# Forgetting mixer: planes of k and q turned per half gate panel, and both parts of the cumulated gate in one plane

### Which function is being tuned?

```python
def mixer_c(h, w_in, forget_bias, q_norm_g, k_norm_g, w_out):
    proj = h @ w_in
    q, k, v, gate, f_logit = split_cols(proj, [D_FOX, D_FOX, D_FOX, D_FOX, N_FOX_HEADS])   # 16 heads of 64
    q = rms_norm(q.reshape(b, t, N_FOX_HEADS, HEAD_DIM), q_norm_g) * (HEAD_DIM ** -0.5)
    k = rms_norm(k.reshape(b, t, N_FOX_HEADS, HEAD_DIM), k_norm_g)
    log_f = jax.nn.log_sigmoid(f_logit + forget_bias)
    cum = jnp.transpose(jnp.cumsum(log_f, axis=1), (0, 2, 1))
    for blk in range(t // Q_BLOCK):               # blocks of 128 queries
        s = q_blk @ k[:k_end].T + cum[:, :, q0:k_end, None] - cum[:, :, None, :k_end]
        prob = softmax(where(q_pos >= k_pos, s, -inf))
        outs.append(prob @ v[:k_end])
    o = concatenate(outs) * jax.nn.sigmoid(gate)
    return o @ w_out
```

### What does the change do?

The sixteen planes are turned in groups of 2, 2, 2, 2, 2, 3 and 3, one group behind each half gate panel (none behind the last), in place of 5, 5 and 6 behind whole panels; ScalarE and VectorE read each group between the two splits of the panel, or at the end of the panel. The high and low parts of the cumulated gate, which were two planes of 64 rows for each half of the partitions, become one plane: 32 rows of the high part and 32 of the low part. The selecting column has ones in two rows, is built by VectorE with two additions of parts of the identity, and one product per head adds both parts. The scores of a pair have four products per head in place of five.

```diff
-    cum_hi, cum_lo, sel = HID_LO[:, 20, :], HID_LO[:, 21, :], HID_LO[:, 18, 0:128]
+    cum_parts, sel = HID_LO[:, 20, :], HID_LO[:, 21, 0:64]
-    TURNS = [range(0, 5), range(5, 10), range(10, 16), range(0)]
+    TURNS = [(0, 1), (2, 3), (4, 5), (6, 7), (8, 9), (10, 11, 12), (13, 14, 15), ()]
...
-                [(sel[r, o:o + 1].to_broadcast([HD, 128]), cum_hi[r, 0:n]) for h, r, o in both],
-                [(sel[r, o:o + 1].to_broadcast([HD, 128]), cum_lo[r, 0:n]) for h, r, o in both]]
+                [(sel[r, o:o + 1].to_broadcast([HD, 128]), cum_parts[r, 0:n]) for h, r, o in both]]
...
             for s_ in range(2):
                 gate_piece(p, s_)
-            for f in TURNS[i]:
+                for f in TURNS[2 * i + s_]:
...
         for i in range(4):
             p = gate_panel(b, i)
-            for s_ in range(2):
-                ahead(hi, act, p, s_)
+            ahead(hi, act, p, 0)
+            placed(TURNS[2 * i])
+            ahead(hi, act, p, 1)
             act.wait_ge(S("panel_out"), P + 14 + i)
             for f in (2 * i, 2 * i + 1):
                 st.sig(nc.scalar.activation(gate[:, f, :], gate[:, f, :], ACT.Sigmoid))
-            for f in TURNS[i]:
-                act.wait_ge(S("fox_turned"), f + 1)
-                o, scale = (k_hi(f), vec("ckg", 0)) if f < DT else (q_hi[:, f - DT, :], qg)
-                nc.scalar.activation(o, PS[:, TURN_BANKS[f % 4], :], ACT.Copy, scale=scale).then_inc(S("fox_hi"), 1)
+            placed(TURNS[2 * i + 1])
             if i == 0:
                 act.wait_ge(S("fox_cum"), 1)
-                st.sig(nc.scalar.activation(sel, env["ident"], ACT.Copy))
-                for half in (slice(0, 64), slice(64, 128)):
-                    st.sig(nc.scalar.activation(cum_hi[half], cum[0:64], ACT.Copy, scale=-1.0))
+                for half in (slice(0, 32), slice(64, 96)):
+                    st.sig(nc.scalar.activation(cum_parts[half], cum[0:32], ACT.Copy, scale=-1.0))
...
+                for half in range(2):
+                    o = env["ident"][:, 64 * half:64 * half + 64]
+                    st.sig(tt(sel[:, 32 * half:32 * half + 32], o[:, 0:32], o[:, 32:64], ALU.add))
+            low(TURNS[2 * i])
             env["ahead"](env["split_lo"], dve, p, 1)
             dve.wait_ge(S("piece_done"), p.N + 2)
             for half in range(2):
                 o = tt(gate[:, 2 * i + half, :], bank(p.slot, half), env["RS"][:, 1, :], ALU.mult)
             o.then_inc(S("panel_out"), 1)
-            for f in TURNS[i]:
...
+            low(TURNS[2 * i + 1])
             if i == 0:
-                dve.wait_ge(S("fox_act"), 8)
-                for half in (slice(0, 64), slice(64, 128)):
-                    st.sig(stt(out=cum_lo[half], in0=cum[0:64], scalar=-1.0, in1=cum_hi[0:64].bitcast(F32), op0=ALU.mult, op1=ALU.subtract))
+                dve.wait_ge(S("fox_act"), 7)
+                for half in (slice(32, 64), slice(96, 128)):
+                    st.sig(stt(out=cum_parts[half], in0=cum[0:32], scalar=-1.0, in1=cum_parts[0:32].bitcast(F32), op0=ALU.mult, op1=ALU.subtract))
```

More of the change, by code:

```diff
@@ L1294, in products @@
         qs = slice(128 * t, 128 * t + 128)
-        both = [(2 * g + i, slice(HD * i, HD * i + HD), HD * i + 2 * g + i) for i in range(2)]
+        both = [(2 * g + i, slice(HD * i, HD * i + HD), 32 * i + 2 * g + i) for i in range(2)]
         return [[(q_hi[r, g, qs], k_hi(g)[r, 0:n]) for h, r, o in both],
@@ L1361, in pe @@
                 gate_piece(p, s_)
-            for f in TURNS[i]:
[L1363 to L1369, removed]
+                for f in TURNS[2 * i + s_]:
+                    pe.wait_ge(S("fox_scaled"), f // DT + 1)
+                    if f >= 4:
+                        pe.wait_ge(S("fox_lo"), f - 3)
+                    for t in range(TT):
+                        src = (k_tok, q_tok)[f // DT][:, t, 128 * (f % DT):128 * (f % DT) + 128]
+                        mm = pe.transpose(PS[:, TURN_BANKS[f % 4], 128 * t:128 * t + 128], src, env["ident"])
+                    mm.then_inc(S("fox_turned"), 1)
         pe.wait_ge(S("fox_lo"), 2 * DT)
-        pe.wait_ge(S("fox_dve"), 6)
+        pe.wait_ge(S("fox_dve"), 8)
         att["pe"](pe, b["unit"], P + 17)
@@ L1408, in act, with placed @@
         st.sig(nc.scalar.activation(tmp, tmp, ACT.Ln, bias=eps[:, 1:2]))
+        def placed(fs):
+            for f in fs:
+                act.wait_ge(S("fox_turned"), f + 1)
+                o, scale = (k_hi(f), vec("ckg", 0)) if f < DT else (q_hi[:, f - DT, :], qg)
+                nc.scalar.activation(o, PS[:, TURN_BANKS[f % 4], :], ACT.Copy, scale=scale).then_inc(S("fox_hi"), 1)
         for i in range(4):
             p = gate_panel(b, i)
-            for s_ in range(2):
-                ahead(hi, act, p, s_)
+            ahead(hi, act, p, 0)
+            placed(TURNS[2 * i])
+            ahead(hi, act, p, 1)
             act.wait_ge(S("panel_out"), P + 14 + i)
@@ L1467, in dve, with low @@
         nc.vector.tensor_scalar(logf, logf, vec("fb", 0), None, ALU.add).then_inc(S("panel_out"), 1)
+        def low(fs):
+            for f in fs:
+                dve.wait_ge(S("fox_hi"), f + 1)
+                o, hi, scale = (k_lo[:, f, :], k_hi(f), vec("ckg", 0)) if f < DT else (q_lo[:, f - DT, :], q_hi[:, f - DT, :], qg)
+                stt(out=o, in0=PS[:, TURN_BANKS[f % 4], :], scalar=scale, in1=hi.bitcast(F32),
+                    op0=ALU.mult, op1=ALU.subtract).then_inc(S("fox_lo"), 1)
         for i in range(4):
@@ L1480, in dve @@
             o.then_inc(S("panel_out"), 1)
-            for f in TURNS[i]:
[L1482 to L1485, removed]
+            low(TURNS[2 * i + 1])
             if i == 0:
-                dve.wait_ge(S("fox_act"), 8)
-                for half in (slice(0, 64), slice(64, 128)):
-                    st.sig(stt(out=cum_lo[half], in0=cum[0:64], scalar=-1.0, in1=cum_hi[0:64].bitcast(F32), op0=ALU.mult, op1=ALU.subtract))
-        dve.wait_ge(S("fox_act"), 14)
+                dve.wait_ge(S("fox_act"), 7)
+                for half in (slice(32, 64), slice(96, 128)):
+                    st.sig(stt(out=cum_parts[half], in0=cum[0:32], scalar=-1.0, in1=cum_parts[0:32].bitcast(F32), op0=ALU.mult, op1=ALU.subtract))
+        dve.wait_ge(S("fox_act"), 13)
         att["dve"](dve, b["unit"], b["mix"])
```

### What did one profiled run look like?

How to read it: one execution, slowest core, us unless ns; L and a number is a source line. 1 busy time by engine, 2 the same in 40 slices (tenths; PEclk the granted TensorE clock), 3 DMA queues, 4 the chain that set the end, 5 groups by cost and what they waited for, 6 DMA issues and landing times.

```text
span 3892.9 us, 55355 instructions
## 1 busy us (share of the span) xinstructions
PE 3633.6 (93%) x21624; PEld 3006.7 (77%) x21624; DVE 1940.5 (50%) x2768; ACT 1486.4 (38%) x2245; POOL 13.0 (0%) x32
## 2 busy tenths in 40 slices
PE   8999986799999999998999997988999979899998
PEld 6888765578887887986788886667888866687887
DVE  3442479654425443346444334446675344466763
ACT  3332431233323333345433234545343335454432
POOL 0000000000000000000000000000000000000000
PEclk9999996799999999999999998999999989999999
DMA  3223220022232333220132331012223310122332
GB/s 115 97 95 95 70 66 4 22 81 96 93 97 81 97 93 96 76 81 23 44 102 94 94 94 55 1 55 82 87 97 96 104 60 1 39 82 92 97 98 91
DMA packets 84102, 296.13 MB, mean 76 GB/s; under 512 B 9504, under 2 KB 9504, under 8 KB 83680
## 3 DMA queue, kind: packets, MB, share of 16 engines
q1 hardware_dynamic: 82512, 288.24, 23.4%
q0 software_dynamic: 1424, 5.51, 0.4%
HBM read 291.61 MB, written 2.10 MB: 75 GB/s over the span
## 4 chain that ended last, share of the span: by engine, by line
PE 87%; DVE 8%; ACT 3%; issue 2%; DMA 1%; SPq 0%; DVEq 0%; ACTq 0%
PE PS L253 22%; PE PS L244 21%; PE PS L245 21%; PE PS L834 3%; PE PS L854 3%; PE PS L330 2%; PE PS L333 2%; PE PS L331 2%; PE PS L364 2%; DVE WK L2253 2%; PE PS L843 2%; PE PS L1034 1%; PE PS L276 1%; PE PS L277 1%; ACT WHI L216 1%
## 5 line engine op out<-in xcount | busy, mean ns | idle before, releaser
L244 PE MATMUL PS<-WK_R,WHI 128*128 128x512 f32 (+1 forms) x3712 | 1444.0, 390 | 11.8 <-ACT WK_R L582 9.8
L245 PE MATMUL PS<-WK_R,WLO 128*128 128x512 f32 (+1 forms) x3712 | 1439.9, 389 | 0.0
L220 DVE TENSOR_TENSOR WLO<-RAW,WHI 128x1024 fp32r<-128x1024 f32 x563 | 689.3, 1225 | 1261.2 <-ACT WHI L216 1257.7
L216 ACT ACTIVATE WHI<-RAW 128x1024 fp32r<-128x1024 f32 x563 | 596.2, 1059 | 1046.7 <-PE PS L253 834.5
L244 PEld LDWEIGHTS PS<-WK_R,WHI 128*128 128x128 f32 x3712 | 698.6, 188 | 166.1 <-issue 17.8
L245 PEld LDWEIGHTS PS<-WK_R,WLO 128*128 128x128 f32 x3712 | 699.2, 188 | 141.2 <-issue 0.7
L253 PE MATMUL PS<-H_LO,WHI 128*128 128x512 f32 x2712 | 682.8, 392 | 4.5 <-DVE H_LO L437 4.2
L253 PEld LDWEIGHTS PS<-H_LO,WHI 128*128 128x128 f32 x2712 | 508.4, 188 | 119.4 <-DVE H_LO L437 16.3
L253 PE MATMUL PS<-HID_LO,WHI 128*128 128x512 f32 x1056 | 263.3, 390 | 0.0
L253 PEld LDWEIGHTS PS<-HID_LO,WHI 128*128 128x128 f32 x1056 | 198.0, 188 | 40.8
L1116 DVE SCALAR_TENSOR_TENSOR SC<-SC,VEC 128x511 f32<-128x511 f32 x176 | 132.2, 751 | 111.6 <-ACT SC L1083 99.7
(11 more groups left out here) (358 smaller groups left out, 3575.4 us busy)
## 6 DMA issues: line engine op xcount, KB each, us to landing
RAW<-in_ffn_gu SPq DMA_DIRECT2D x176, 512.0 KB, 3.4
RAW<-in_f_up SPq DMA_DIRECT2D x88, 512.0 KB, 3.6
RAW<-in_ffn_dn SPq DMA_DIRECT2D x64, 512.0 KB, 3.5
RAW<-in_c_in SPq DMA_DIRECT2D x32, 512.0 KB, 3.5
RAW<-in_f_dn SPq DMA_DIRECT2D x32, 512.0 KB, 3.5
RAW<-in_ffn_dn SPq DMA_DIRECT2D x32, 384.0 KB, 3.1
RAW<-in_a_in SPq DMA_DIRECT2D x22, 512.0 KB, 3.4
RAW<-in_b_out SPq DMA_DIRECT2D x16, 512.0 KB, 3.6
```

Of the source, the lines that this page charges most:

```text
L216: nc.scalar.activation(WHI[:, slot, :], RAW[:, slot, :], ACT.Copy).then_inc(S("w_hi"), 1)
L220: nc.vector.tensor_tensor(WLO[:, slot, :], RAW[:, slot, :], WHI[:, slot, :].bitcast(F32), ALU.subtract).then_inc(S("w_lo"), 1)
L244: pe.matmul(o, WHI[:, slot, w], hi(k), start=(first and b_ == 0), stop=False)
L245: pe.matmul(o, WLO[:, slot, w], hi(k), start=False, stop=False)
```

### How long did it take before?

| what | value |
|---|---|
| median of 3 runs | 3902.05 us (3901.27 to 3906.43) |
| profiled execution, its own time | 3894.71 us |
| profiled execution, span | 3892.9 us |
| TensorE matmul busy | 3633.6 us (93%) |
| TensorE weight load busy | 3006.7 us (77%) |
| VectorE busy | 1940.5 us (50%) |
| ScalarE busy | 1486.4 us (38%) |
| share of the chain that ended last | TensorE 87%, VectorE 8%, ScalarE 3%, issue 2%, DMA 1% |
| mean granted TensorE clock | 0.962 |

### Faster or slower?

New time over old: 0.9931, so faster.

With the change the kernel takes 3874.53 us (median of 6 runs, 3866.57 to 3885.16) against 3901.7 us before (6 runs); the ratio is 0.9931, with a 95% interval of 0.9913 to 0.9948, so 20 to 34 us less. The profiled execution took 3874.93 us, with a span of 3873.1 us.

The account below looks back on a forecast made before the run. The prediction took TensorE, by its idle time, to bound the stage changed, with VectorE the next limit in the attention: 3902 - 19.5 (gate stretch) - 4 (attention) = 3878.5 us, between 3871 and 3889.

Parts of the forecast that it names:

- 20.7 us of lost time: First gate matmul to first score: TensorE's 71.9 us less 51.2 us of work; about 19.5 us expected back.
- The mechanism: Gate panels: with two or three planes per half panel, no turn meets a bank filled less than 5.4 us before.
- The work: Gate stretch on TensorE: four panels at 10.9 us and four times sixteen transposes at 1.91 us, 51.2 us.
- The side that was named as the strongest way to be slower: Late weight splits stop TensorE at eight half panels, 53 us in place of 20.7, giving 3930 us; slower: chance 0.03.
- the attention's term: Attention, eight pairs: fewer score products save 0.66 us a pair on the chain, limited by VectorE; 4 us taken.
- the bound in the prediction: Attention: VectorE waits only 0.52 us a pair for scores, so eight pairs give at most 4.2 us.

### Why was the prediction right, and where it was off?

**The main cause: a group of transposes that needs a PSUM bank twice.** The prediction read 20.7 us of lost time between the first gate matmul and the first score, from five or six planes going through four banks at a panel's end, and expected 19.5 us of them back. That was right: the stretch went from 71.9 to 50.8 us, 21.1 us. Before, TensorE stood idle for 13.7 us in three stops of about 4.6 us, each until VectorE had read the first plane of the group, and 7.4 us more went into matmuls at a lower clock (mean granted 0.86, after 1.00). With the turns changed alone the stretch was 50.8 us and the kernel took 0.9939 of the time before (0.9919 to 0.996); with the cumulated gate's plane changed alone it was 71.8 us.

**The mechanism was right, and the runs narrow it.** The prediction put the gain down to turning so few planes at a time that no turn meets a bank filled less than a half panel before. That holds with larger groups too: with groups of four planes, three of them behind whole panels as in the kernel before, the stretch took 50.7 us, although ScalarE read the first plane only 5.2 us after its turn began. So neither groups of two and three nor reads between the splits were needed. The lateness of the reads costs nothing while TensorE has the next panel's matmuls to run; the fifth plane, in line ahead of those matmuls, is what stopped them. The Trainium skill, PSUM — Partial Sum Buffer, "Engine vs sequencer instructions", says that matmuls start and complete in program order and that the queues of ScalarE and VectorE are strictly first in, first out. For TensorE the trace agrees: before, independent gate matmuls stood behind a transpose that waited 4.62 us.

**The work was a little over-estimated.** Four panels and 64 transposes were put at 51.2 us; they take 50.8. One reason shows with groups of four planes: sixteen transposes in a row show as 1.91 us, but the next matmul starts 1724.51 - 1722.84 = 1.67 us after the first of them.

**The side that was named as the strongest way to be slower didn't come.** Weight splits behind the planes in the queues were to come late. The splits that stood behind reads of planes ended at least 2.8 us ahead of their pieces, and TensorE has no idle time in the stretch.

**The step that failed is the size of the attention's term: 4 us expected, 1.9 measured.** The prediction saw that a fifth of the score products of the second to fourth unit on the chain is 0.66 us a pair, that VectorE waits only 0.52 us a pair and is the next limit, and took nearly all of that 0.52, eight times. But a pair went from 9.77 to 9.48 us, 0.29 us, and the wait from 0.52 to 0.24 us. What is saved ahead of the fourth unit's scores is lost again: TensorE's next transposes now wait 0.20 us for ScalarE's copy, which stands behind the rounding of the pair's output, which in turn waits 0.61 us for VectorE to write that output. From VectorE's mask of one fourth unit to these transposes a pair takes 6.44 us (1808.07 to 1814.51), and took 6.47 before (1822.71 to 1829.18): nothing to speak of is gained there. From the transposes to the next such mask, over the fourth unit's own scores, it takes 3.04 us in place of 3.30, and that is what a pair gained. So a second chain, over VectorE and ScalarE, was already level with TensorE's before: the copy ended about 0.15 us ahead of the start of these transposes in both kernels (1829.02 to 1829.18 and 1814.36 to 1814.51). Where ScalarE rounds the output behind the copy, the pair takes 9.24 us in the one run, VectorE waits for nothing, and the chain runs over VectorE alone. So the bound in the prediction was true (9.77 - 9.24 = 0.53 us a pair, and 90.6 - 87.6 = 3.0 us for the attention), but the chain through the output's rounding held the pair at 9.48.

**Nor is it had eight times.** Split at VectorE's mask of the second and of the eighth pair's fourth unit (at 1803.16 and 1861.75 us before, at 1789.09 and 1846.00 us after), the attention has a head, six steady pairs and an end, in us:

| kernel | head | six pairs | end | sum |
|---|---|---|---|---|
| before | 22.45 | 58.59 | 9.60 | 90.6 |
| whole change | 22.28 | 56.91 | 9.59 | 88.8 |
| turns alone | 20.96 | 58.60 | 9.60 | 89.2 |
| gate's plane alone | 20.04 | 56.93 | 10.49 | 87.5 |

Of the 1.9 us, 1.7 came from the six steady pairs and 0.2 from the head. In the head TensorE is granted half of the full clock (0.50) for a while, and that while differs from kernel to kernel: the same attention code as before, with the turns alone, has a head 1.5 us shorter, and the whole change's attention code, with the gate's plane alone, one 2.2 us shorter and an end 0.9 us longer. So differences of 1 to 2 us between whole attentions say little; the steady pairs do.

**The sum.** 21.1 + 1.9 = 23.0 us stood in the two stretches, 23.5 us had been forecast. The two misses, 1.6 us too little in one term and 2.1 us too much in the other, nearly cancel, and that is luck. The medians differ by 27.2 us, with an interval of 20 to 34 us. The 4.2 us beyond the two stretches are not shown to come from the change; unchanged stretches vary by as much (over six kernels with the same code ahead of it the first gate matmul starts up to 7.2 us apart).

### What carries over to other kernels?

Count the buffers that a burst needs: where one more item than there are banks stands in an in-order queue ahead of independent work, the late read of the first item becomes idle time (4.6 us, three times here). A burst no larger than the banks cost nothing, though its first item was read 5.2 us after its turn began; but the reads have to be done before the next burst comes to the same banks, and with four planes at a time the margin was under 1 us where the next group came half a panel later. The lower clock after each stop made the loss half as large again (7.4 us beside 13.7), so a stop cost more than its idle time. Where products are taken from a loop over three engines, ask which of them come behind the last point at which another engine joins; those ahead of it were lost to the next chain here (0.29 us of a possible 0.53 us a pair was gained). That chain was level with the first in the trace before, where it showed as no wait at all: compare when the copy ends with when the transposes start.

### What was not expected of the hardware?

The clock at the head of the attention. In all kernels TensorE waits there about 3 us (2.96 to 3.07) for the last gate panel and then about 2.5 us (2.45 to 2.57) for the first exponentials, and the granted clock falls to 0.50 of full. These are the first 19.3 us from the first score, of the kernel before, of the whole change, of the turns alone and of the gate's plane alone (the mean granted clock is the third column from the right):

```profile
1780.70:1800.00 19.30, 12.84 (x96) 9.69 (x96) 12.93 (x31) 11.11 (x31) 0.00 (x0) 0.73 0.08 31
```

```profile
1766.80:1786.10 19.30, 13.19 (x82) 9.68 (x82) 12.82 (x30) 11.09 (x31) 0.00 (x0) 0.65 0.08 28
```

```profile
1763.30:1782.60 19.30, 12.98 (x115) 9.93 (x114) 14.27 (x33) 11.70 (x32) 0.00 (x0) 0.82 0.09 28
```

```profile
1781.30:1800.60 19.30, 12.29 (x105) 9.08 (x106) 14.81 (x35) 12.23 (x33) 0.00 (x0) 0.82 0.09 30
```

With groups of four planes it is 0.65 as well. The two kernels with 0.82 are those whose attention was 1.3 and 1.5 us shorter than that of a kernel with the same attention code. The Trainium skill, TensorE: Matmul & The Clock Gate, "A second HAM failure mode: psum-queue depth-cycling", tells of a kernel that cycles through its PSUM banks, in which frequent short idle times between groups of matmuls make the clock swing between its two levels. The swing agrees with the stops at the transposes before (4.6 us, 0.86 in the mean) and with this head, where the idle times are 2.5 to 3 us. Why the clock stays low longer with the whole change is open: one profiled execution of each kernel doesn't tell a cause from chance.
